# Gate weights of the MLP as a tensor of 4 KB rows, in an encoder layer on eight cores

### What is the reference?

```python
cs = jax.nn.silu(c)                                     # (8, 1024)
mod = cs @ w_ada[l] + b_ada[l]                          # (B, 6D)
sh1, sc1, gt1, sh2, sc2, gt2 = [mod[:, i * D:(i + 1) * D] for i in range(N_MOD)]
...                                                     # mixer: Fourier + neighbourhood attention
h2 = modulate(rms_norm(x, g_ffn[l]), sh2, sc2)
up = dwconv_centred(h2 @ w_up[l], conv_w[l], conv_b[l]) # (B, 2048, 5632)
a = jax.nn.silu(up[..., :D_FF]) * up[..., D_FF:]
x = x + gt2[:, None, :] * (a @ w_down[l])
return rms_norm(x, g_final)
```

### What was edited?

The last sixth of `w_ada` becomes an input tensor of its own, `w_gt2`, laid out by the host as eight slices of 128 partitions by 1024 numbers, so that what one partition gets lies in one row of 4 KB; before, a partition's part of a slice was eight rows of 512 bytes. The load reads it whole. The first two down tiles also get a class and a group name of their own, with entries in the rank table, where a few other numbers move by one to five.

```diff
-    "g2.P": 405, "g2.E": 405, "down.L": 405, "down.P": 405, "down.E": 405, "last.P": 407, "last.E": 406, "last.L": 407}
+    "g2.P": 405, "g2.E": 405, "down.L": 405, "down0.L": 405, "down0.P": 405, "down0.E": 405, "down.P": 405, "down.E": 405, "last.P": 405,
+    "last.E": 405, "last.L": 405}
...
+    w_ada = np.asarray(inp["w_ada"][0], f32)
...
-        "w_ada": np.ascontiguousarray(np.asarray(inp["w_ada"][0], f32).reshape(8, 128, 6, 4, 256).transpose(2, 3, 1, 0, 4)),
+        "w_ada": np.ascontiguousarray(w_ada[:, :5120].reshape(8, 128, 5, 4, 256).transpose(2, 3, 1, 0, 4)),
+        "w_gt2": np.ascontiguousarray(w_ada[:, 5120:].reshape(8, 128, 8, 128).transpose(2, 1, 0, 3).reshape(8, 128, 1024)),
...
-    w_ada = din("w_ada", [6, 4, 128, 8, 256])
+    w_ada = din("w_ada", [5, 4, 128, 8, 256])
+    w_gt2 = din("w_gt2", [8, 128, 1024])
...
-            load("pool", w, w_ada[5, q // 2, :, :, (q % 2) * 128:(q % 2 + 1) * 128], f"wup{n % NWUP}", 524288, tag="wada", prio=5.0)
+            load("pool", w.rearrange("p c n -> p (c n)"), w_gt2[q], f"wup{n % NWUP}", 524288, tag="wada", prio=5.0)
...
         for t in range(NT):
+            P.cls = 3.4 if t < 2 else 4.0
+            P.grp = "down0" if t < 2 else "down"
             xt = xd[t % NXD]
```

### Where does the old version spend its time?

How to read it: one execution, slowest core, us unless ns; L and a number is a source line. 1 busy time by engine, 2 the same in 40 slices (tenths; PEclk the granted TensorE clock), 3 DMA queues, 4 the chain that set the end, 5 groups by cost and what they waited for, 6 DMA issues and landing times.

```text
span 777.0 us, 12145 instructions; the slowest of 8 cores (769.1 to 777.0 us)
## 1 busy us (share of the span) xinstructions
PE 734.6 (95%) x5079; PEld 372.2 (48%) x5079; DVE 536.2 (69%) x756; ACT 408.4 (53%) x614; POOL 57.6 (7%) x107
## 2 busy tenths in 40 slices
PE   0499999999999999999999999999999899999996
PEld 0444456756555555444444444444444444444444
DVE  2420368789998876789989898898988734444444
ACT  4635578867899968654544545454454221111112
POOL 0011000100000000111011110111111100000000
PEclk9789999999999999999999999999999989999999
DMA  8999865686507885433343333433335823323222
GB/s 269 266 242 177 232 196 143 105 165 167 164 29 209 260 212 195 76 45 64 55 67 55 49 62 53 68 55 53 58 54 55 111 105 109 109 108 109 109 84 80
DMA packets 38758, 93.71 MB, mean 121 GB/s; under 512 B 11824, under 2 KB 12208, under 8 KB 37680
## 3 DMA queue, kind: packets, MB, share of 16 engines
q0 software_dynamic: 22000, 30.02, 26.7%
q1 hardware_dynamic: 16560, 62.65, 24.3%
q10 hardware_dynamic: 144, 0.26, 0.1%
HBM read 106.16 MB, written 16.78 MB: 158 GB/s over the span
## 4 chain that ended last, share of the span: by engine, by line
PE 88%; DMA 5%; issue 3%; ACT 2%; DVE 1%; POOL 1%; SPq 0%; DVEq 0%; POOLq 0%
PE ps L755 86%; PE ps L760 3%; DMA xs<-x 2%; DMA mst<-w_ada 2%; DMA wup<-w_ada 1%; POOL wup L738 1%; ACT pT L780 0%; ACT hT L823 0%; ACT xn L848 0%; DVE fy L786 0%; ACT yfb L780 0%; ACT xn L780 0%; ACT rstd L780 0%; DVE kT L825 0%; SPq L738 0%
## 5 line engine op out<-in xcount | busy, mean ns | idle before, releaser
L755 PE MATMUL ps<-hT,wup 128*128 128x512 bf16 x1408 | 304.5, 379 | 0.0
L755 PEld LDWEIGHTS ps<-hT,wup 128*128 128x128 bf16 x1408 | 137.6, 98 | 165.2
L755 PE MATMUL ps<-wd,aT 128*128 128x512 bf16 (+1 forms) x726 | 155.1, 377 | 0.0
L792 DVE SCALAR_TENSOR_TENSOR accv<-ps,colp_s,accv 128x1023 f32<-128x1023 f32 (+1 forms) x88 | 112.6, 1279 | 33.0 <-ACT accv L780 32.2
L792 DVE SCALAR_TENSOR_TENSOR accg<-ps,colp_s,accg 128x1023 f32<-128x1023 f32 (+1 forms) x88 | 112.6, 1280 | 3.5 <-ACT accg L780 2.0
L755 PEld LDWEIGHTS ps<-wd,aT 128*128 128x128 bf16 x726 | 71.7, 99 | 82.3 <-issue 3.3
L780 ACT ACTIVATE accg<-ps,colp_s 128x1024 f32<-128x1024 f32 x44 | 53.0, 1205 | 93.4 <-PE ps L755 93.4
L755 PE MATMUL ps<-hT,win 128*128 128x512 bf16 x384 | 90.7, 388 | 1.4 <-ACT hT L823 1.4
L780 ACT ACTIVATE jd<-xd 128x1024 bf16<-128x1024 f32 (+2 forms) x18 | 17.3, 962 | 133.1 <-DVE xd L786 133.1
L780 ACT ACTIVATE sgm<-accg 128x1024 bf16<-128x1024 f32 x44 | 46.5, 1057 | 44.9 <-DVE accg L792 44.8
L780 ACT ACTIVATE pT<-ps 128x1024 bf16<-128x1024 f32 x64 | 63.0, 1023 | 8.3 <-PE ps L755 8.1
(11 more groups left out here) (132 smaller groups left out, 721.6 us busy)
## 6 DMA issues: line engine op xcount, KB each, us to landing
wup<-w_up POOLq DMA_DIRECT2D x44, 256.0 KB, 4.5
mst<-w_ada SPq DMA_DIRECT2D x8, 1024.0 KB, 6.6
xs<-x SPq DMA_DIRECT2D x16, 512.0 KB, 7.2
xr<-x SPq DMA_DIRECT2D x16, 512.0 KB, 5.0
x2s<-xr SPq DMA_DIRECT2D x16, 512.0 KB, 4.4
xd<-x2s SPq DMA_DIRECT2D x16, 512.0 KB, 3.5
y<-xd SPq DMA_DIRECT2D x15, 512.0 KB, 2.6
stb<-w_ada POOLq DMA_DIRECT2D x12, 512.0 KB, 6.7
```

What stands on the lines that cost most here:

```text
L755: return [e.matmul(of(), lhsT=l, rhs=r, start=s0, stop=s1) for of, l, r, s0, s1 in items]
L792: return P.add("dve", lambda e: e.scalar_tensor_tensor(out=out, in0=in0() if callable(in0) else in0, scalar=s, in1=in1() if callable(in1) ...
```

### How fast was the old version?

| | before |
|---|---|
| time, median of the runs | 778.35 us (least 777.1) |
| the profiled execution: time; longest span (core 7) | 778.55 us; 777.0 us |
| spans of the eight cores, 0 to 7 | 769.6, 772.6, 775.5, 773.5, 772.7, 770.7, 769.1, 777.0 us |
| core 7, busy: TensorE matmul, VectorE, ScalarE, GpSimd | 734.6 us (95%), 536.2 us (69%), 408.4 us (53%), 57.6 us (7%) |
| an up weight load (`wup<-w_up`, 44 of them): GpSimd issue; median from issue to landing | 0.53 us; 4.5 us |
| the last three gate loads (`wup<-w_ada`) on core 7: GpSimd issue; from issue to landing, least, median, most | 0.87 us; 7.4, 8.6, 9.2 us |

### What happened to the run time?

The kernel needs nearly the same time, 0.26% less.

| | before | after |
|---|---|---|
| median of 15 runs; least | 777.61 us; 776.92 us | 776.0 us; 774.18 us |
| ratio to before, 95% interval | | 0.9974 [0.9966, 0.9982] |
| the profiled execution: time; longest span | 778.55 us; 777.0 us (core 7) | 776.82 us; 775.3 us (core 0) |
| spans of the eight cores, 0 to 7 | 769.6, 772.6, 775.5, 773.5, 772.7, 770.7, 769.1, 777.0 us | 775.3, 771.1, 767.5, 770.6, 774.0, 770.5, 774.6, 773.5 us |

The kernel became 0.26% faster, about 2 us, within 2%. The median before is that of all 15 runs measured beside the change, 0.7 us under the 778.35 us that stood at hand for the forecast. Disturbed runs, of 893 to 918 us and present on both sides, are left out of the ratio.

A forecast was written before the change was run, and what follows sets the result against it. TensorE bounds the end of the up projection, waiting for the last gate slices. Core 7: 777.0 - 2.7 - 3.5 = 770.8 us; core 2 sets the end at 775.5 - 2.15 = 773.4, plus 1.5 gives 774.8 us; range 771.0 to 778.3 us.

The forecast's parts named there:

- what bounds and what moves: End of the up projection: TensorE waits only for the last gate slices; matmuls, evictions, other loads and order stay.
- the waits: TensorE at gate slices 5 and 6: 1.15 and 1.57 us on core 7 go or shrink to some tenths.
- the landing from the up weight loads: Last three gate loads: land after 4.5 us instead of 7.4 to 9.2, slices 5 and 6 near 615 and 616 us.
- GpSimd's shorter issue: Gate slice loads on GpSimd: long rows issue in 0.53 us instead of 0.87.
- The clock: Core 7, 22 us from 618 us: granted clock 0.84 after the waits, costing about 3.5 us, counted as regained.
- The sum by core: Whole span: core 7 falls to 770.8 us; core 2, 775.5 - 2.15 = 773.4 us, then sets the end.
- The strongest rival: Gate stretch: fallen clock stays, last activation chunk becomes the wait, second core falls too; about 782 us, no chance of its own.

### Why was the prediction right, and where its sizes were off?

The main cause is TensorE's waiting for the last gate weights, which the long rows bring sooner. Before, it stood 1.61 us per core for slices 5 and 6 (mean of eight cores), after 0.53 us, and the stretch from the first gate matmul to the end of the core's span (its end stretch) fell from 163.92 to 162.35 us; the measured gain is 0.26%, about 2 us. With the long rows given to the last three slices alone the kernel took 775.66 us, 0.9982 [0.9967, 0.9996] of before; with them given to the first five alone 778.13 us, 1.0001 [0.9985, 1.0017].

- **Right: what bounds and what moves.** The forecast said that TensorE waits there only for gate slices 5 and 6, that shorter landing would shorten these waits, and that matmuls, order and classes change nothing. In both traces every wait of that place ends with a gate load, and the order of all engines is the same.
- **Too large: the waits.** It took the landing from the up weight loads, which have the same long rows: 4.5 us from issue, so slices 5 and 6 near 615 and 616 us on core 7, which is 5.6 and 6.6 us behind the first gate matmul, and waits of some tenths at most. With the change they landed 6.10 and 7.88 us behind it (mean of eight cores; 7.07 and 9.02 us before). That is the step that was mis-sized: 2.15 us taken off core 2 as if its waits went, where the mean wait went by 1.08 us. From issue to landing the last three gate loads took 5.64, 6.90 and 8.12 us with long rows and 6.39, 7.46 and 8.25 us before. They run together and beside residual loads of 512 KB, but not beside all four, as the forecast had it: only the first is issued with them, the second when slice 5 has landed. With the residual loads held back until the gate weights were in, long rows landed in 4.15, 5.01 and 5.70 us and no core waited; short rows landed in 5.41, 6.64 and 7.24 us with 0.87 us of waits, and the kernel took 775.82 us, 0.997 [0.9958, 0.9982] of before, as good as the change.
- **GpSimd's shorter issue: how much of the gain it makes is open.** One load takes 0.53 us to issue where it took 0.87, so GpSimd is done with slices 5, 6 and 7 earlier by 0.56, 0.94 and 1.27 us, and they land earlier by 0.97, 1.14 and 1.06 us behind the first gate matmul. By these numbers the earlier issue could make most of the gain beside the residual loads. A run that set the three loads 0.17 us further apart does not settle it, because slices 5 and 6 were issued at most 0.1 us later in it; they landed within 0.1 us of the change, with waits of 0.68 us.
- **The clock.** The forecast gave the slowest core 3.5 us back for a clock of 0.84 behind its waits. With the change the clock is 1.00 there on all eight cores, and the one core that had fallen has an end stretch, without its waits, of 161.9 us instead of 164.9: 3.0 us. But it had fallen on one core of eight, so it could not move the slowest of eight by as much, which the forecast saw.
- **The sum by core was not one that repeats.** It took the second slowest core of one execution, less its waits, as the end. Which core is slowest is settled mostly ahead of the up projection: the cores reach the gate between 605.9 and 612.5 us, and another core comes last each time. That the sum came near was in part luck: in the execution profiled after, core 2 has no wait at all and ends first, at 767.5 us, and core 0 sets the end at 775.3 us. The mean of the end stretch, 1.57 us shorter, is nearer to the measured gain. The forecast of 774.8 us stands for 0.46% of 778.35 us, not for the 0.4% that it names, and the time came out at 776.0 us, 1.2 us over it, although the longer series put the time before 0.7 us lower.
- **The strongest rival** that the forecast named was that the last activation chunk would take over as the wait, that the clock fall would stay, and that a second core would fall too, at about 782 us. Its sum adds 3.5 us to core 7, which had already fallen; on core 2 it gives about 780.5 us. None of it came: with the residual loads held back, no wait of any kind stood at this place, and the clock was 1.00.

The Trainium skill, "DMA: Bandwidth & Descriptors", section "Specifications", says that a DMA needs pieces of at least 512 bytes for line rate. The trace agrees in kind: pieces of 512 bytes read, 256 written, kept the engines busy 8.9 us each for three loads where long rows took 5.4 us. The Trainium skill, on the same page, "DMA: Bandwidth & Descriptors", section "Queues, rings and completion order", says that a DMA engine turns between its queues packet by packet. That goes with the landing of long rows, which beside residual loads is 1.5 to 2.4 us longer (5.64 against 4.15, 8.12 against 5.70), though no run here shows the turning itself.

### What carries over to other kernels?

A load that lands sooner is worth only the wait that it ends, so read the waits of the stretch on every core, and price the new landing from loads that run beside the same traffic, not from the whole program's median. Before cutting a transfer, see what is issued beside it and whether that is urgent: the first residual load here could wait some 7 us more, and behind the gate weights it cost nothing, while the last waits went. Ask too which of the neighbours are in flight at that moment: a program that limits its bytes in flight issues the later ones only as the earlier land. Time a landing from a fixed event, such as the first matmul of the stretch, when the change also moves the issue; the time from issue alone hides that part. On eight cores compare means over the cores of the stretch that changed; the slowest core's own span mixes it with whatever put that core behind.

### What did the runs show of the hardware that was not expected?

From the gate slices to 640 us the clock fell only behind waits of this kind. In the eight profiles (64 cores) it is below 1.00 there on six cores, each of which had just waited for gate weights (1.77, 2.07, 2.12, 2.72, 2.76 and 3.19 us in sum); the rest of their end stretch was 163.4 to 164.9 us where the others have 161.5 to 162.2 us, so a fall costs 1.5 to 3.0 us, between half as much as the waits themselves and a little more than they. On core 7 before, the granted clock is 0.50 from 620 to 625 us, the lower of the two levels, 1.2 GHz. Four other cores that waited 2.07 to 2.64 us kept their clock, so the length of the waits alone does not decide it; what does stays open. In the run with the long rows on the last three slices, core 6, by stretches:

```profile
610.00:618.00 8.00, 7.50 (x64) 4.46 (x63) 7.04 (x10) 1.62 (x2) 1.61 (x3) 1.00 0.64 114
618.00:630.00 12.00, 10.63 (x58) 5.49 (x60) 4.23 (x9) 0.76 (x1) 0.00 (x0) 0.86 0.62 166
```

TensorE waited 1.15 and 0.62 us, until 618.70 and 619.94 us, and then the 21 down matmuls behind took 6.26 us instead of the 4.91 us that they take elsewhere:

```profile
620.72 6.26 PE L757 MATMUL ps<-wd,aT 128*128 128x512 bf16 x21
```

The second surprise is how little of the rows' gain shows under load. Behind the first gate matmul, long rows bring the three slices 1.5, 2.2 and 2.5 us sooner than short ones when no residual load runs beside them, and 1.0, 1.1 and 1.1 us sooner beside the first residual load. From issue to landing the third load differs by 1.5 us in the first case and by 0.1 us in the second.
